# Five projections of a decoder layer issued ahead of a stage's end: three in the mLSTM's last chunks, two ahead of the attention's last turn

### What is the reference?

```python
def reference(x, mem, ...):                        # x: (8, 4096, 1024) float32
    h = rmsnorm(x, norm_g)
    x_m, o_m, z_m, q_d, k_d, v_d, z_d, q_c, z_c = split(h @ w_in)      # 9 x 512 columns
    y_m = (mlstm + head layernorm + skip * x_cv) * silu(z_m)           # 4 heads of 128, chunks of 128
    # q_d, k_d: (B, H, 2, S, 64), v_d: (B, H, S, 128), causal, H = 4
    lam = exp(sum(lam_q1 * lam_k1)) - exp(sum(lam_q2 * lam_k2)) + 0.2
    p = softmax(q_d k_d / 8);  od = (p[0] - lam * p[1]) @ v_d
    y_d = rmsnorm(od) * 0.8 * silu(z_d)
    km, vm = rmsnorm(mem) @ w_mem_kv                                   # 256 rows of memory
    y_c = softmax(q_c km / sqrt(128)) @ vm * silu(z_c)
    return rmsnorm(x + concat(y_m, y_d, y_c) @ w_out)
```

### What was edited?

Three projections of the attention's first block (keys, queries, values) are issued by TensorE in the mLSTM's block, into banks 0, 1 and 2: behind the update of chunk 30, behind the update of chunk 31, and between the last two `back` transposes. They are evacuated in the attention's block as before, and the other nine of the twelve follow there, no longer behind the wait for GpSimd's memsets; the twelve take the banks in another order. The arithmetic of lambda moves behind the twelve projections on ScalarE, and among and behind their evacuations on VectorE. The queries and the gate of the tail's first unit are issued in the attention's block, ahead of its last turn. Semaphores are passed between the stages for this.

```diff
front_out(1)
+            def attention_ahead(i):
+
+                wd = diff_weights(shared, 0, i)
+                pe.wait_ge(d_w[0][i], 16)
+                pe.wait_ge(m_free[i], sum(u % NR == i for u in range(len(order))))
+                if i < 2:
+                    for c in range(8):
+                        m = pe.matmul(ps[i][:], lhsT=wd[:, c, :], rhs=hT[:, c, 0:512], start=c == 0, stop=c == 7,
+                                      skip_group_check=True)
+                else:
+                    for tt in range(4):
+                        for c in range(8):
+                            m = pe.matmul(ps[i][:, tt * 128:(tt + 1) * 128], lhsT=hT[:, c, tt * 128:(tt + 1) * 128],
+                                          rhs=wd[:, c, :], start=c == 0, stop=c == 7, skip_group_check=True)
+                m.then_inc(d_rot, 1)
+
             scores(0)
             for c in range(NT):
                 attend(c)
                 update(c)
+                if c == NT - 2:
+                    attention_ahead(0)
+                if c == NT - 1:
+                    attention_ahead(1)
                 if c < NT - 5:
                     front_block((c + 5) // 4, (c + 5) % 4)
                 if c + 1 < NT:
                     front_out(c + 2)
                 if c >= 1:
                     back(c - 1)
+            attention_ahead(2)
             back(NT - 1)
...
 
-    uses = [("job", i, (7, 0, 1, 2, 3)[i % 5]) for i in range(NPRO)]
+    uses = [("job", i, (0, 1, 2, 3, 7)[i % 5]) for i in range(NPRO)]
     for s in range(LASTIT):
...
+            def cross_ahead():
+
+                pe.wait_ge(d_exp, NS)
+                for j, ahead in ((0, c_pq), (1, c_pz)):
+                    pe.wait_ge(c_w[0][j], 16)
+                    for c in range(8):
+                        m = pe.matmul(ps[j][:], lhsT=cross_weights(shared, 0, j)[:, c, :], rhs=hT[:, c, 0:512],
+                                      start=c == 0, stop=c == 7, skip_group_check=True)
+                    m.then_inc(ahead, 1)
+
+            for i in range(3, NPRO):
+                project(i)
             pe.wait_ge(d_init, 1)
-            for i in range(NPRO):
-                project(i)
             for s in range(LASTIT):
                 if s < NS:
                     scores(s)
                 if LA <= s < NS + LA:
                     values(s - LA)
+                if s == TURN + NS - 1:
+                    cross_ahead()
                 if s in TURN_AT:
                     turn(TURN_AT[s])
...
         @block.scalar
         def _(act):
-            act.wait_ge(d_lam, 2)
-            act.activation(out=lamt[:, 2:4], in_=lamt[:, 0:2], func=AF.Exp).then_inc(d_lam_a, 1)
-
             def gate(i):
 
                 if JOBS[i][2] == 3:
 
             for i in range(NPRO):
                 gate(i)
+            act.wait_ge(d_lam, 2)
+            act.activation(out=lamt[:, 2:4], in_=lamt[:, 0:2], func=AF.Exp).then_inc(d_lam_a, 1)
             for s in range(NS):
...
             ends = {e: n for n, e in enumerate(END)}
-            for i in range(NPRO):
+            for i in range(4):
                 evacuate(i)
+            dve.scalar_tensor_tensor(out=j64[:], in0=part[:, 64:128], scalar=1.0, in1=part[:, 128:192], op0=ALU.mult,
+                                     op1=ALU.mult, accum_out=lamt[:, 0:1]).then_inc(d_lam, 1)
+            dve.wait_ge(d_lam, 1)
+            dve.scalar_tensor_tensor(out=j64[:], in0=part[:, 192:256], scalar=1.0, in1=part[:, 256:320], op0=ALU.mult,
+                                     op1=ALU.mult, accum_out=lamt[:, 1:2]).then_inc(d_lam, 1)
+            for i in range(4, NPRO):
+                evacuate(i)
+            dve.wait_ge(d_lam_a, 1)
+            dve.tensor_tensor(out=lamt[:, 4:5], in0=lamt[:, 2:3], in1=lamt[:, 3:4], op=ALU.subtract).then_inc(d_lam, 1)
+            dve.wait_ge(d_lam, 3)
+            dve.tensor_scalar(out=lamt[:, 5:6], in0=lamt[:, 4:5], scalar1=0.2, scalar2=-1.0, op0=ALU.add,
+                              op1=ALU.mult).then_inc(d_lam, 1)
+
+            dve.tensor_scalar(out=dgs[:], in0=part[:, DG:DG + 4], scalar1=0.4, scalar2=None, op0=ALU.mult).then_inc(d_lam, 1)
+            dve.wait_ge(d_lam, 5)
             for s in range(LASTIT):
...
                     out_half(k, 0)
                 if 2 <= i <= NU + 1:
                     turn(i - 2)
-                if i < NU:
+                if 1 <= i < NU:
                     queries(i)
                 if k >= 0:
                     out_half(k, 1)
                 if 3 <= i <= NU + 2:
                     values(i - 3)
-                if i < NU:
+                if 1 <= i < NU:
                     gate(i)
 
         @block.scalar
...
```

More of the change, by code:

```diff
@@ L70, in build_nc @@
         o_w = sem("o_w")
+        d_rot, c_pq, c_pz = sem("d_rot"), sem("c_pq"), sem("c_pz")
         wm_cm = nc.sbuf_tensor("wm_bf", [128, 8, 1536], BF16)
@@ L75, in build_nc @@
                     cstt, part, (mask_bf, ident_bf), (kmT, vm1), xmy, hT, wm_bf,
-                    shared, d_w)
+                    shared, d_w, d_rot)
         wm_cm.__exit__(None, None, None)
@@ L79, in build_nc @@
         diff_stage(nc, sbuf, sem, ps, psw, win_v, part, mask_bf, ident_bf, hT, ydT,
-                   shared, d_w, c_w)
+                   shared, d_w, c_w, d_rot, c_pq, c_pz)
         tail_stage(nc, sbuf, sem, ps, psw, (win_v, wout_v, fg_d, x_d, out_d), ident_bf, hT, kmT, vm1, xmy[:, :, 4:4 + S_LEN], ydT,
-                   cstt, shared, c_w, o_w)
+                   cstt, shared, c_w, o_w, c_pq, c_pz)
     return nc
@@ L99, in mlstm_stage @@
 def mlstm_stage(nc, sbuf, sem, ps, psw, consts_d, weights_d, rows_d, cstt, part, small_bf, mem_kv, xmy, hT, wm_bf,
-                shared, d_w):
+                shared, d_w, d_rot):
     cst_d, par_d = consts_d
@@ L897, in diff_stage @@
 def diff_stage(nc, sbuf, sem, ps, psw, win_v, part, mask_bf, ident_bf, hT, ydT,
-               shared, d_w, c_w):
+               shared, d_w, c_w, d_rot, c_pq, c_pz):
     d_init, d_lam, d_lam_a = sem("d_init"), sem("d_lam"), sem("d_lam_a")
-    d_rot, d_z = sem("d_rot"), sem("d_z")
+    d_z = sem("d_z")
     d_rfree = [sem("d_rfree%d" % i) for i in range(8)]
@@ L1112, in _ @@
         def _(dve):
[L1113 to L1125, removed]
             def evacuate(i):
@@ L1228, in _, with tail_stage @@
                     normalise(ends[s - LA - 4])
-def tail_stage(nc, sbuf, sem, ps, psw, dram, ident_bf, hT, kmT, vm1, ymT, ydT, cstt, shared, c_w, o_w):
+def tail_stage(nc, sbuf, sem, ps, psw, dram, ident_bf, hT, kmT, vm1, ymT, ydT, cstt, shared, c_w, o_w, c_pq, c_pz):
     win_v, wout_v, fg_d, x_d, out_d = dram
-    c_pq, c_qe, c_pz, c_th, c_ze = (sem("c_" + n) for n in ("pq", "qe", "pz", "th", "ze"))
+    c_qe, c_th, c_ze = (sem("c_" + n) for n in ("qe", "th", "ze"))
     c_s, c_mx, c_exp, c_rl, c_nm = (sem("c_" + n) for n in ("s", "mx", "exp", "rl", "nm"))
```

### Where does the old version spend its time?

One profiled execution on the slowest core, in us unless ns is written; L12 is line 12 of the kernel. 1 busy time (PEld: TensorE's weight loads), 2 busy tenths in 40 slices (PEclk: granted clock), 3 DMA queues, 4 the chain that ended last, 5 costly groups with the idle time before them and its releaser, 6 DMA issues. The chain is left out here.

```text
span 1503.7 us, 34653 instructions; the slowest of 8 cores (1492.9 to 1503.7 us)
## 1 busy us (share of the span) xinstructions
PE 1355.2 (90%) x11307; PEld 778.3 (52%) x11464; DVE 766.3 (51%) x2190; ACT 925.7 (62%) x1583; POOL 315.4 (21%) x464
## 2 busy tenths in 40 slices
PE   3899799986799999899998999989997899999997
PEld 2555455554455565555555555645554444445543
DVE  3554488897363332633326333264332655666664
ACT  3553588876167777576775767757695544454452
POOL 6641288888000010000010000010002000000000
PEclk9999899998899999999999999999998999999999
DMA  9950000040000003000030000030004514333323
GB/s 208 237 172 24 1 2 2 9 43 9 1 2 2 2 2 30 1 2 2 2 30 2 2 2 2 2 29 2 2 2 51 105 57 126 121 119 125 127 85 112
DMA packets 72571, 69.66 MB, mean 46 GB/s; under 512 B 30288, under 2 KB 64208, under 8 KB 72400
## 3 DMA queue, kind: packets, MB, share of 16 engines
q1 hardware_dynamic: 39120, 52.34, 10.8%
q0 software_dynamic: 33280, 15.10, 8.8%
HBM read 65.75 MB, written 16.78 MB: 55 GB/s over the span
## 5 line engine op out<-in xcount | busy, mean ns | idle before, releaser
L1107 ACT ACTIVATE pt<-psw 128x1024 bf16<-128x1024 f32 (+1 forms) x576 | 510.3, 963 | 179.7 <-PE psw L1045 176.9
L1062 PE MATMUL psw<-V,pt 128*128 128x129 bf16 x4224 | 344.4, 223 | 11.8 <-DVE osb L1160 6.2
L1062 PEld LDWEIGHTS psw<-V,pt 128*128 128x128 bf16 x4224 | 242.7, 98 | 136.8 <-issue 131.6
L1045 PE MATMUL psw<-qd,shared 64*128 64x512 bf16 (+3 forms) x1152 | 215.1, 368 | 6.4 <-ACT pt L1107 2.6
L997 POOL TENSOR_TENSOR dsm<-dsm,dmhalf 128x4 f32<-128x4 f32 x32 | 32.3, 1011 | 725.7 <-DVE dsm L1187 725.7
L1023 PE MATMUL psw<-hT,shared 128*128 128x512 bf16 x688 | 167.1, 381 | 16.5 <-POOL V L994 6.5
L369 PE MATMUL psw<-hT,wm_bf 128*128 128x512 bf16 x489 | 119.7, 385 | 6.6 <-DMA wm_bf<-w_in 3.1
L1348 PE MATMUL psw<-hT,shared 128*128 128x512 bf16 x484 | 117.8, 386 | 4.2 <-PEq L938 1.7
L1023 PEld LDWEIGHTS psw<-hT,shared 128*128 128x128 bf16 x768 | 71.2, 98 | 82.9 <-issue 14.6
L1045 PEld LDWEIGHTS psw<-qd,shared 64*128 64x128 bf16 x1152 | 59.5, 92 | 97.8 <-issue 51.0
L1217 DVE TENSOR_TENSOR pt<-pt,mask_bf 128x256 bf16<-128x256 bf16 x128 | 37.0, 289 | 103.2 <-ACT pt L1107 102.5
(11 more groups left out here) (202 smaller groups left out, 2050.5 us busy)
## 6 DMA issues: line engine op xcount, KB each, us to landing
hT<-x SPq DMA_DIRECT2D x32, 512.0 KB, 5.9
out<-hT SPq DMA_DIRECT2D x32, 512.0 KB, 3.3
shared<-w_in POOLq DMA_DIRECT2D x24, 256.0 KB, 7.2
kT<-x SPq DMA_DIRECT2D x9, 512.0 KB, 6.5
zs<-x SPq DMA_DIRECT2D x8, 512.0 KB, 6.8
scr<-x SPq DMA_DIRECT2D x8, 512.0 KB, 7.2
vc<-x SPq DMA_DIRECT2D x7, 512.0 KB, 7.4
shared<-w_kv POOLq DMA_DIRECT2D x8, 256.0 KB, 8.7
```

Of the source, the lines that this page charges most:

```text
L1045: x = pe.matmul(pair(s)[:, m, f:512], lhsT=keys(h, kb * 128, 128)[r, :], rhs=qdb[(8 * h + g) % NQ][r, f:512], start=True, stop=True, skip_ ...
L1062: x = pe.matmul(ps[4 + a // 3][:, (a % 3) * 129:(a % 3 + 1) * 129], lhsT=ptb[s % NP][:, m, t * 128:(t + 1) * 128], rhs=V1b[h % 2][:, kb, : ...
L1107: act.activation(out=ptb[s % NP][:, :, f:512], in_=pair(s)[:, :, f:512], func=AF.Exp).then_inc(d_exp, 1)
```

### How fast was the old version?

| | |
|---|---|
| median of three executions | 1509.02 us |
| profiled execution, its own time | 1505.27 us |
| its span on the slowest core | 1503.7 us (all cores 1492.9 to 1503.7) |
| TensorE (PE) busy | 1355.2 us, 90% |
| ScalarE (ACT) busy | 925.7 us, 62% |
| VectorE (DVE) busy | 766.3 us, 51% |
| GpSimd (POOL) busy | 315.4 us, 21% |
| granted TensorE clock, mean of each core | 0.976 to 0.979 |

### Did it help?

Run time went down by 0.6%.

The changed kernel took 1498.16 us (median; 1496.76 to 1498.72). Timed against the kernel before, its time is 0.994 of it, 95% interval 0.9921 to 0.996: about 9 us faster (6.0 to 11.9 us). The profiled execution took 1498.02 us. Only executions are compared in which neither die ran at a lower granted clock than the other; one of the kernel before that did took 1607.45 us.

A forecast was written before the change was run, and what follows sets the result against it. Latency, not TensorE's work, was taken to set the time where the change acts. Gains of 4.8 us (5.5 + 0.5 - 1.2) and 3.8 us in the tail took 1509.0 to 1500.4 us; predicted 1500.6, range 1496.5 to 1505.5 us.

The forecast's parts named there:

- The attention's prologue: Start of the attention: three projections leave the path, 5.5 us less, and the other nine start at the barrier, 0.5 us less.
- The slow restart: Granted clock 0.50 stays at the attention's start, on other projections; in the tail it falls on the scores and second unit.
- Lambda's arithmetic hides: Attention's start: lambda's arithmetic, moved later, should hide behind TensorE's work; no time was charged for it.
- The last chunk's scores 1.1 us late: End of the mLSTM: the first moved projection delays the last chunk's scores by about 1.1 us.
- the mLSTM's end 1.2 us: The last chunk's chain hangs on its late scores; the sum charges 1.2 us against the attention's gain.
- The attention's 576 steps unchanged: Attention's steps behind the prologue: the sum held no term for a change in their time.
- The tail 3.8 us less: Two projections, 3.6 us in a chain, move into the 6.72 us wait before the attention's last turn; 3.8 us gained.
- The way to no gain: Late scores cost the mLSTM about 3 us, the tail keeps only 1 us of its 3.8; about 1506 us.

### Why was the prediction right in time and sign, with terms off in opposite directions?

The forecast was 1500.6 us, faster (range 1496.5 to 1505.5; its terms add up to 8.6 us less, 1500.4 us). Measured: 1498.16 us, 0.994 of the time before (0.9921 to 0.996), about 9 us. The main cause is the one that it named. TensorE's projections stood on the path at the start of two stages, and the change puts them into gaps in which TensorE waited. Two runs show the halves: with only the three of the attention moved the kernel was 4.4 us faster (0.9971, 0.9958 to 0.9983), with only the tail's two moved 5.0 us (0.9967, 0.9954 to 0.9981). A third run computed all five in the gaps and once more in their old places, and took the time of before (1.0001, 0.999 to 1.0012). So it is the work off the path that pays, and not a TensorE that the gaps' work keeps at full clock: in that run's profiled execution the cores' mean granted clock rose too, from 0.976-0.979 to 0.980-0.984, for nothing. One part of the gain is the clock's all the same, 1.3 us in the tail (below).

Point by point:

- **The attention's prologue, 6.0 us less (5.5 for three projections, 0.5 for starting at the barrier and not behind GpSimd's memset).** Right: 5.4 and 0.5 us on the slowest core. From the mLSTM's last product to the attention's first scores, the median core went from 29.94 to 24.02 us. The slow restart stayed, as forecast: granted clock 0.50 in the first 1.7 us, before and after.
- **Lambda's arithmetic hides.** Right: TensorE's wait ahead of the first scores was 1.90 us on the slowest core (2.10 before), and what ended it was still VectorE's last evacuation of the prologue.
- **The last chunk's scores 1.1 us late, the mLSTM's end 1.2 us.** The first part is right: 0.98 us (1.48 to 2.46 us behind the emptying of the bank). The end came only 0.55 us later. The rest came back through the clock, in one of two places. On four cores (0, 4, 6, 7) the last chunk's norm starts 1.0 us later behind the emptying of the bank (13.23 against 12.23 us), and the transposes behind it ran faster: 0.63 us on the slowest core, where they had taken 1.09 us (0.92 us on core 4). On the other four the norm starts only 0.6 us later (12.83 us), as the matmuls of the last attended sums ran at full clock (on core 3 each took 0.22 us, against 0.32 us before). Here the clock did pay, with some 0.4 us.
- **The attention's 576 steps unchanged (the sum had no term for them).** This step failed. They took 744.0 us on the median core instead of 741.5. 1.1 us of it is a fall of the clock to 1.2 GHz behind the wait of 1.9 us ahead of the first scores; the first projection behind it took 2.8 to 3.1 us instead of 1.9 on seven of eight cores. The same wait (2.0 to 2.1 us) had no such price before, on any core. The time for which TensorE had been at full clock doesn't tell the two apart: up to the first scores it was 21.2 to 21.4 us before, 15.9 to 16.2 us on the seven cores that fell, and only 15.5 us on the one that didn't. With the wait filled by a projection computed for nothing, that projection behind the scores took 1.90 us again, on all cores. The other 1.5 us, on five of the cores, is at the start of head 2 (800 us), where a values' projection met a stretch at half clock: 3.49 instead of 1.95 us. Why it met it is open; in other kernels of this study the same places gained or lost the same amount. So this half was worth 4.4 us timed with the three moved alone (3.1 us by its stages in that run's trace, beside a forecast of 4.8).
- **The tail 3.8 us less.** The mechanism was right, the size too small. From the last values to the tail's first scores it went from 13.83 to 9.41 us, 4.4 us less, and to the first output projection from 48.87 to 43.15 us, 5.7 us in all. The forecast added 0.2 us to the two projections' price in a chain at full clock (3.6 us), as the slow restart would pass to what follows. But they had opened the tail partly at half clock: 15 of the 16 matmuls alone took 4.76 us, and the first scores came 4.6 us behind the first of them. The slow restart did pass to the second unit, as forecast (its two projections took 5.91 us), but it cost little there: TensorE had idled between units in the kernel before (0.85, 1.17 and 0.67 us from the first scores to 1172 us, for VectorE and ScalarE). The other 1.3 us are a fall of the clock that no longer happened. In the kernel before six cores ran at half clock again from 8.4 to 11.8 us behind the tail's first scores, and took 35.0 us from there to the first output projection; the two that did not took 33.56 us. In the changed kernel no core did, and they took 33.7 us (median). The forecast had no term for it; why the fall stays away is open.
- **The way to no gain** (3 us lost in the mLSTM, 1 us kept in the tail) didn't occur: 0.55 us and 5.7 us. Its price was 1506 us; that comes out if the 3 us are charged on top of the 1.2 of the sum (1506.2), and in their place it would be 1505.0 us.

The misses nearly cancel: 2.6 us that the steps took more, against 1.9 us too little credit in the tail and 0.65 us too much charged to the mLSTM's end. That the total came out close is partly luck.

The Trainium skill, page "TensorE: Matmul & The Clock Gate", section "HAM oscillation — how this bites in real kernels", describes a loop in which a wait of about 3 to 5 us for a DMA between bursts of matmuls sends the engine back to its low clock, so that the next burst starts slow. This case's traces show the same pattern, with 2.83 against 1.90 us for the same eight matmuls behind a wait of 1.90 us. They differ from it in size: here 1.90 us was enough on seven cores, and 2.0 to 2.1 us in the kernel before was not, on any. The same page, "What's actually happening", says that the moment of the change isn't tied to the start of the kernel. One core of eight escaping, and the loss at head 2 coming on five, would fit that; no run here shows that it is the reason.

### What carries over to other kernels?

Where a stage starts with work of one engine that needs nothing of the stage before but its inputs, and that engine waits at the end of the stage before, the work can be taken off the path there. Its worth in a chain at full clock is about the least that a place gave here (5.4 us for three projections worth 5.5, 4.4 us for two worth 3.6). Whether the slow clock of the place comes on top depends on what follows: at the start of the attention other projections took over the slow restart, in the tail it fell where TensorE waited anyway. Ask two things of the gap: what stands behind it in program order (here the last chunk's scores, 1 us late), and how long the engine idles afterwards. A shortened prologue moves the next wait, and the work behind that wait may then run slow: here it took 1.1 us of a gain of 5.9.

### What did the runs show of the hardware that was not expected?

- A wait of 1.9 us was followed by half clock on seven of eight cores, while one of 2.0 to 2.1 us at the same place of the program, in the kernel before, was followed by full clock on all. The one core without the fall had been at full clock for the shortest time of the eight (15.5 us up to the scores, the others 15.9 to 16.2).
- A higher mean granted clock is no gain in itself: with all five projections computed in the gaps and again in their old places it rose to 0.980-0.984 in the profiled execution, and the time stayed at 1.0001 of that before.
- A stretch at half clock costs what stands in it. A projection of 32 small matmuls took 3.49 instead of 1.95 us; in the kernel before, one core had half clock from 987.0 to 997.3 us where the other seven had it for a third as long, and took only 0.4 us longer over the attention's steps. Where such stretches fell differed between cores of one execution: a second stretch of it in the tail's first units cost 1.5 us on the six cores that had it.
